# Last down thirds and output projections in two passes, latent then context columns, with each part's norm made under the pass that follows

**Profile.** The page is one execution under the profiler, slowest core; times in us unless marked ns, Lnnn a source line. Parts: engine busy times, 40 slices in busy tenths (PEclk is TensorE's granted clock), DMA queues, the critical chain, the costliest instruction groups (busy, mean ns, idle before and its releaser), DMA issues.

```text
span 3326.2 us, 43360 instructions
## 1 busy us (share of the span) xinstructions
PE 3124.7 (94%) x16548; PEld 2631.2 (79%) x16548; DVE 1545.7 (46%) x2674; ACT 830.2 (25%) x1075; POOL 223.7 (7%) x203
## 2 busy tenths in 40 slices
PE   7999999998779998999999999999997779999998
PEld 4888888877568887888888788888875557778886
DVE  2556555743473336565556522222244464343333
ACT  3211212232232222211111321221233233332223
POOL 1000000107000010000000100000015000100001
PEclk9999999999889998999999999999999889999999
DMA  6334433321002222443443122122121103323331
GB/s 195 108 115 119 120 113 118 93 68 48 10 7 60 66 78 81 126 120 108 127 120 103 56 62 65 57 63 63 52 65 47 32 11 90 96 79 98 89 96 62
DMA packets 455595, 273.30 MB, mean 82 GB/s; under 512 B 9754, under 2 KB 453828, under 8 KB 455492
## 3 DMA queue, kind: packets, MB, share of 16 engines
q1 hardware_dynamic: 454404, 268.42, 28.0%
q10 hardware_dynamic: 1088, 3.47, 0.3%
HBM read 269.77 MB, written 2.10 MB: 82 GB/s over the span
## 4 chain that ended last, share of the span: by engine, by line
PE 84%; DVE 8%; ACT 4%; issue 2%; SPq 1%; DMA 0%; DVEq 0%; ACTq 0%
PE ps L977 75%; PE ps L995 2%; PE ps L1034 2%; DVE wlo L1278 1%; DVE states L830 1%; PE ps L553 1%; DVE hlo L1366 1%; ACT whi L1152 1%; PE ps L524 1%; PE ps L515 1%; PE ps L1016 1%; DVE x L1451 1%; SPq L906 1%; DVE htmp L1356 1%; DVE macc L1293 0%
## 5 line engine op out<-in xcount | busy, mean ns | idle before, releaser
L977 PE MATMUL ps<-hhi,whi 128*128 128x512 f32 (+1 forms) x3088 | 882.3, 353 | 35.2 <-DVE wlo L1278 35.2
L977 PE MATMUL ps<-hlo,whi 128*128 128x512 f32 (+1 forms) x3088 | 875.0, 351 | 0.0
L977 PE MATMUL ps<-hhi,wlo 128*128 128x512 f32 (+1 forms) x3088 | 873.8, 350 | 0.0
L1278 DVE TENSOR_TENSOR wlo<-wraw,whi 128x1024 fp32r<-128x1024 f32 x386 | 481.2, 1248 | 713.2 <-ACT whi L1152 708.9
L1152 ACT ACTIVATE whi<-wraw 128x1024 fp32r<-128x1024 f32 x386 | 407.2, 1055 | 1057.2 <-PE ps L977 1024.6
L977 PEld LDWEIGHTS ps<-hhi,whi 128*128 128x128 f32 x3088 | 496.1, 190 | 124.4 <-DVE wlo L1278 34.8
L977 PEld LDWEIGHTS ps<-hlo,whi 128*128 128x128 f32 x3088 | 496.1, 189 | 84.3 <-issue 0.5
L977 PEld LDWEIGHTS ps<-hhi,wlo 128*128 128x128 f32 x3088 | 495.7, 189 | 84.4
L977 PE MATMUL ps<-mhi,whi 128*128 128x512 f32 (+1 forms) x1424 | 403.9, 351 | 3.0 <-DVE wlo L1278 2.7
L977 PE MATMUL ps<-mlo,whi 128*128 128x512 f32 (+1 forms) x1424 | 400.9, 349 | 0.0
L977 PE MATMUL ps<-mhi,wlo 128*128 128x512 f32 (+1 forms) x1424 | 400.7, 349 | 0.0
(11 more groups left out here) (161 smaller groups left out, 2166.8 us busy)
## 6 DMA issues: line engine op xcount, KB each, us to landing
wraw<-in_ffn_up SPq DMA_DIRECT2D x176, 512.0 KB, 3.8
modraw<-in_w_mod SPq DMA_DIRECT2D x66, 1024.0 KB, 5.2
wraw<-in_ffn_down SPq DMA_DIRECT2D x64, 512.0 KB, 3.9
wraw<-in_w_in SPq DMA_DIRECT2D x64, 512.0 KB, 4.0
wraw<-in_ffn_down SPq DMA_DIRECT2D x32, 384.0 KB, 3.4
wraw<-in_w_out SPq DMA_DIRECT2D x16, 512.0 KB, 3.9
first_mod<-in_w_mod SPq DMA_DIRECT2D x6, 1024.0 KB, 12.1
wraw<-in_w_br_pool SPq DMA_DIRECT2D x16, 256.0 KB, 2.8
```

The source lines that it names most:

```text
L977: mm = nc.tensor.matmul(o, w[:, slot, k, :], a[:, k * NT + t0:k * NT + t0 + n], start=(k == 0 and w is whi and a is hi), stop=last)
L1278: nc.vector.tensor_tensor(wlo[:, slot2], wraw[:, slot4], whi[:, slot2].bitcast(F32), ALU.subtract).then_inc(lo_split, 1)
```

**Old kernel.**

- median of 3 runs: 3329.16 us (3322.38 to 3334.05)
- profiled execution, span: 3326.2 us
- busy: PE, DVE, ACT, POOL: 94%, 46%, 25%, 7%
- PE waiting for `wlo` (VectorE) before the products: 53.4 us in 28 waits
- PE waiting for `hlo` in the first pairs: 21.7 us in 9 waits
- start to start of full-rate products, 512 and 256 columns: 0.235 us and 0.118 us
- layer 0, last down third of the first FFN, one pair with a job (638.10 to 653.06 us): 14.96 us
- `wlo` split, `whi` split of one unit: mean 1248 ns, 1055 ns
- granted TensorE clock 670 to 680 us, 684 to 690 us: 0.50, 1.00

**Reference program.**

```python
h = modulate(x, norm_w, shift, scale)          # rmsnorm(x, w) * (1 + scale) + shift
a, b = jnp.split(h @ w_up, 2, axis=-1)         # 1024 -> 2 * 2816
x = x + 0.5 * g1 * ((silu(a) * b) @ w_down)    # first FFN
yx = token_mixer(modulate(x, ...), ...)        # w_in, pooling, gated linear attention, sigmoid gates, w_out
x = x + g2 * yx
x = x + 0.5 * g3 * swiglu(modulate(x, ...), ffn2_up, ffn2_down)
# the same for the context tokens, but in layer 1 these stop after the mixer's states
return rmsnorm(x, final_norm_w)
```

**Modification.** The last down third (but not of the last FFN) and both output projections become two phases: the first does all units for the latent columns, the second for the context columns, with the weights loaded and split once in each. In layer 1, where the output projection has latent columns only, the two are the halves of these. Each part has its own sums, root, reciprocal and spread. The first part's norm is summed and spread in the second pair of the second phase, and its chunks are made from there on; the second part's is summed and spread inside the next phase's first pair. The modulation jobs leave the last down thirds: six of them move to later phases.

```diff
+LATENT_HALVES = ((0, SEQ // 2), (SEQ // 2, SEQ // 2))
...
+    def add_halves(kind, layer, ffn, halves, **more):
+
+        for half, part in enumerate(halves):
+            add(kind, layer, DC // 2, ffn, parts=(part,), half=half, **more)
+
     def add_ffn(layer, ffn, jobs):
...
     def add_ffn(layer, ffn, jobs):
+        end = layer == DEPTH - 1 and ffn == 1
+        parts = LATENT if end else BOTH
         for t, (_, n) in enumerate(THIRDS):
-            add("up", layer, n, ffn, t, jobs[2 * t])
-            add("down", layer, DC // 2, ffn, t, jobs[2 * t + 1])
+            add("up", layer, n, ffn, t, jobs[2 * t], parts=parts)
+            if t < len(THIRDS) - 1 or end:
+                add("down", layer, DC // 2, ffn, t, jobs[2 * t + 1], parts=parts)
+            else:
+                add_halves("down", layer, ffn, BOTH, third=t)
 
     left = DEPTH * MODJ - START_JOBS
     slots = [n for _, k in THIRDS for n in (k, DC // 2)]
...
             if ffn == 1:
                 add("proj", layer, 9, units=17)
-                add("gates", layer, 2 * DC)
-                add("out", layer, DC // 2)
+                add("gates", layer, 2 * DC, parts=parts_of("gates", layer))
...
-                room = n if not first else (n - 2, 4, 8, 4, 6, 4)[s]
+                room = n if not first else n - 2 if s == 0 else n
+                if s == len(slots) - 1:
+                    room = 0
...
+    def norm_parts(nxt):
+
+        return LATENT_HALVES if nxt["layer"] == DEPTH - 1 and nxt["ffn"] == 1 and nxt["kind"] == "up" else phase_parts(nxt)
...
+            def first_pair(unit, buf, parts, base, between=lambda n_pt: None, inside=lambda n_pt, k: None):
+
+                halves = parts is LATENT_HALVES
...
+                        if s == 0:
+                            inside(n_pt, k)
...
+                            o = pair_ps(buf, s, LATENT[0])[:, t0:t0 + n] if halves else pair_ps(buf, s, pt)
+                            opens, closes = (t0 == 0, t0 > 0) if halves else (t0 == 0 or s == 0, t0 == 0 or s == 1)
...
+            def norm_spread(n, parts, jobs):
+
+                pe.wait_ge(mod_done, jobs)
                 pe.wait_ge(rec_ready, n + 1)
-                for b in range(nb):
-                    mm = nc.tensor.transpose(bank(6, b * P, P), tok[:, b:b + 1].to_broadcast([P, P]), ident[:])
+                for pt in parts:
+                    for b in part_blocks(pt):
...
+            def second_half(n_ph):
+
+
+                def inside(n_pt, k):
+                    if n_ph and plan[n_ph - 1]["half"] == 1:
+                        before = plan[n_ph - 1]
+                        if (n_pt, k) == (0, 2):
+                            norm_sum(before["norm"], before["parts"])
+                        if (n_pt, k) == (0, DC - 1):
+                            a = 4 * plan[n_ph]["layer"] + (1 if plan[n_ph]["kind"] == "proj" else 3 * plan[n_ph]["ffn"])
+                            pe.wait_ge(ht_ready, h_base(a) + DC)
+                            norm_spread(before["norm"], before["parts"], jobs_before(before))
+                return inside
...
+                                if ph["half"] == 1 and 2 * i + h == 1:
+
+                                    first = plan[n_ph - 1]
+                                    if s == 0:
+                                        norm_sum(first["norm"], first["parts"])
+                                    else:
+                                        norm_spread(first["norm"], first["parts"], jobs_before(first))
...
+                                if ph["half"] == 1:
+                                    first = plan[n_ph - 1]
+                                    if 2 * i + h == 1 and s == 2:
+                                        root(first["norm"], first["parts"])
+                                    if 2 * i + h >= 2 and s == 2:
+                                        norm_chunk(ph, 2 * i + h - 2)
...
+                if ph["half"] == 1:
+                    split_hi(*second_unit(plan[n_ph + 1]))
+                    for i in range(2, DC):
+                        norm_chunk(ph, i)
+                        if i == DC - 3:
+                            root(ph["norm"], ph["parts"])
+                    for i in range(DC, 2 * DC):
+                        norm_chunk(ph, i)
...
+                            if ph["half"] == 1 and 2 * i + h == 1:
+                                first = plan[n_ph - 1]
+                                reciprocals(first["norm"], first["parts"])
...
+                                if ph["half"] == 1 and 2 * i + h == 1:
+                                    nxt, which = followed(ph)
+                                    amplitudes(nxt["layer"], which)
+                                    dve.wait_ge(bc_ready, plan[n_ph - 1]["norm"] + 1)
+                                    norm_chunk(ph, 0)
+                                if ph["half"] == 1 and 2 * i + h > 1:
+                                    norm_chunk(ph, 2 * i + h - 1)
...
+                if ph["half"] == 1:
+                    nxt, which = followed(ph)
+                    split_lo(*second_unit(nxt))
+                    for i in range(3, DC):
+                        norm_chunk(ph, i)
+                        if i == DC - 2:
+                            reciprocals(ph["norm"], ph["parts"])
+                    dve.wait_ge(bc_ready, ph["norm"] + 1)
+                    for i in range(DC, 2 * DC):
+                        norm_chunk(ph, i)
+                    if which == 1:
+
+                        nc.vector.tensor_copy(rstd[:], ps[:, 3072:3072 + NT])
+                    norm_chunk(ph, 2 * DC)
...
+            def clear_squares(n, parts):
+
+
+                at_least(pool, var_ready, n - (1 if parts[0][0] else 0))
+                t0, c = parts[0][0], sum(pt[1] for pt in parts)
```

More of the change, by code:

```diff
@@ L83, with add @@
 LATENT = ((0, SEQ),)
+LATENT_HALVES = ((0, SEQ // 2), (SEQ // 2, SEQ // 2))
 def make_plan():
     plan, unit, pair, job = [], 0, 0, START_JOBS
-    def add(kind, layer, pairs, ffn=0, third=0, jobs=0, units=None):
+    def add(kind, layer, pairs, ffn=0, third=0, jobs=0, units=None, parts=BOTH, half=None):
         nonlocal unit, pair, job
         units = 2 * pairs if units is None else units
-        plan.append(dict(kind=kind, layer=layer, ffn=ffn, third=third, unit=unit, pair=pair,
+        plan.append(dict(kind=kind, layer=layer, ffn=ffn, third=third, unit=unit, pair=pair, parts=parts, half=half,
                          pairs=pairs, units=units, job=job if plan else job - 2, jobs=jobs))
         unit, pair, job = unit + units, pair + pairs, job + jobs
+    def add_halves(kind, layer, ffn, halves, **more):
+        for half, part in enumerate(halves):
+            add(kind, layer, DC // 2, ffn, parts=(part,), half=half, **more)
     def add_ffn(layer, ffn, jobs):
+        end = layer == DEPTH - 1 and ffn == 1
+        parts = LATENT if end else BOTH
         for t, (_, n) in enumerate(THIRDS):
-            add("up", layer, n, ffn, t, jobs[2 * t])
-            add("down", layer, DC // 2, ffn, t, jobs[2 * t + 1])
+            add("up", layer, n, ffn, t, jobs[2 * t], parts=parts)
[3 more added lines that the diff above has]
+                add_halves("down", layer, ffn, BOTH, third=t)
     left = DEPTH * MODJ - START_JOBS
@@ L150, in phase_parts @@
 def phase_parts(ph):
-    if ph["layer"] == DEPTH - 1 and ph["ffn"] == 1 and ph["kind"] in ("up", "down"):
-        return LATENT
-    return parts_of(ph["kind"], ph["layer"])
+    return ph["parts"]
 def build(nc, t):
@@ L372, in segments @@
     def segments(ph):
-        if ph is plan[-1]:
+        if ph is plan[-1] or ph["half"] == 1:
             return [(a, a + 1, False) for a in range(ph["pairs"] // 2)]
@@ L408, in last_norm_out, with cond_of, part_blocks, followed @@
         return (ph["kind"] == "down" and ph["third"] == 2) or ph["kind"] == "out"
-    norm_of = {}
     for n_, ph_ in enumerate([p for p in plan if last_norm_out(p)]):
-        norm_of[(ph_["layer"], ph_["kind"], ph_["ffn"])] = n_ + 1
+        ph_["norm"] = n_ + 1
+    LAST_NORM = plan[-1]["norm"]
+    def cond_of(part):
+        return int(part[0] >= SEQ)
+    def part_blocks(part):
+        return range(part[0] // P, (part[0] + part[1]) // P)
+    def followed(ph):
+        n_ph = plan.index(ph)
+        nxt = plan[n_ph + 2 - ph["half"]]
+        return nxt, {"proj": 1}.get(nxt["kind"], 2 * nxt["ffn"])
+    def norm_parts(nxt):
+        return LATENT_HALVES if nxt["layer"] == DEPTH - 1 and nxt["ffn"] == 1 and nxt["kind"] == "up" else phase_parts(nxt)
     def m_base(l, ffn, third=0):
@@ L450, in proj_tensor @@
             if n == 0:
-                first_pair(unit, pair % 2, BOTH, h_base(4 * l + 1))
+                first_pair(unit, pair % 2, BOTH, h_base(4 * l + 1), inside=inside)
                 unit += 2
@@ L765, in proj_vector, with gla_vector @@
                 read_out()
[L767 removed]
+    def gla_vector(dve, steps, l, u0, h_step, split_gates):
         nb = blocks(l)
```

(103 more changed lines are left out.)

135 lines of the change are left out of this document (34 added, 101 removed).

**After the run.** Change in run time: +3.1%.

The kernel after takes 3432.46 us (median of 4 runs, 3430.96 to 3434.31), the kernel before 3329.61 us (median of 4, 3322.38 to 3334.05): ratio 1.0311, 95% interval 1.0291 to 1.033. It is slower, as forecast, but by 103 us instead of 22, and outside the range of 3318 to 3380 us.

A forecast was written before the change was run, and what follows sets the result against it. The prediction took the x-update, squares and splits chain to bound narrow passes: three down norms lose 27 us, output passes 1 to 3 and about 7, jobs return about 8; some 28 us slower, 22 kept, giving 3351 us, range 3318 to 3380.

The forecast's parts named there:

- The price of narrow passes: Context down passes: the chain shortens only to about 4.0 us against 2.1 us units, near 2 us lost per pair.
- the latent down pass: Latent part of a split down pass: takes 3.6 us more than its products.
- The second pair: Second pair of the second pass: waits about 3.5 us for root, table load, reciprocal and spread, plus 1.4 us of sums.
- A down norm: Each of three down norms: 15 us lost in the passes against 6 us saved, 9 us net, 27 us together.
- The output projection of layer 0: Its 8-chunk output pass, cut in two, loses 1 to 3 us net.
- that of layer 1: Layer 1's output pass, cut into latent halves of 2.8 us units, loses about 7 us.
- the sum of 28 us: Whole kernel: down norms and output passes lose, moved jobs give back; some 28 us slower, of which 22 was kept.
- The gain at the norms: Next pair starts some 4 us after the pass, held by VectorE's chunks, ends after about 26 us: 6 us saved each.
- The moved jobs: Moving six modulation jobs out of the 14.95 us down-pass pairs gives back about 8 us.
- 6 us were taken off the sum: Of some 28 us slower, 22 kept, since a latent norm under way may overlap better than counted.
- one way to a faster kernel: Half-pass splits run ahead of the chain without stall: four 10 us gains and moved jobs, about 3285 us; faster 0.15.

**Why the direction was right and the size was wrong.**

**Main cause.** The kernel is 103 us slower because the five passes that became two lose 101.6 us (279.0 to 380.6 us) while the next phase's second pair starts only 8.9 us sooner, summed over the five (a pass here is the last down third of an FFN or an output projection, cut by the change into one pass for the latent and one for the context columns, or into two latent halves). Two things make most of the loss, each shown by a run. With the splits of the second pass cut to one chunk in eight (light splits), the passes lose 35.6 us less (3386.75 us for the kernel instead of 3432.46). With the first part's norm made after the second pass instead of in it (late norm), they lose 39.0 us less (3410.45 us), and with both 79.2 us less (3374.45 us). The overlap that the change is built for loses more than it hides: 39.0 us in the passes against 18.0 us gained behind them.

**The price of narrow passes: right in mechanism.** The forecast took from the latent-only last third that a chain of x update, squares, high part and low part (3285.24 to 3290.10 us) would outlast a narrower unit. It does: TensorE's wait for split weights went from 53.4 to 101.4 us. A context pair was reckoned at a chain of 4.0 us and a unit of 2.1 us, 6.1 us, and took 6.5 and 6.8 us; with the output projection's units of 2.8 us that makes 6.8 us, and its narrow pairs took 7.2 to 7.5 us; the latent down pass was to lose 3.6 us against its 33.8 us of products and lost 5.4. The forecast had the chain right and its prices too low, by 0.4 to 0.7 us in a narrow pair and 1.8 us in a latent pass.

**The second pair: the term that failed most.** TensorE makes the first part's norm in the second pair of the second pass: it sums the squares, multiplies one unit, waits for the root and the reciprocal, spreads the result and multiplies the other unit. The forecast priced this at 1.4 us of sums, 3.5 us of waiting and spreading and full-clock products: about 9 us, or 11 with the stall that it counted for every pair. In the down thirds it took 15.6 to 16.2 us. The wait was about right (3.09 us, and 0.7 us for the spread). The sums took 5.0 us, for two reasons. Each of the 12 products with `ones` appears as two records (24 in all), as the 18 of the kernel before already did (36): 24 records took 2.6 us at the full clock, with light splits, and 1.4 us is about what 12 take. And here they ran at half clock. So did the unit after them, 0.213 us from start to start instead of 0.115, 4.0 us instead of 2.1, and most of the other unit. The granted clock had fallen to 0.50 (1.2 GHz of 2.4) at 2498.9 us, after TensorE had spent 3.17 us of the pair before waiting for a split. The Trainium skill, "TensorE: Matmul & The Clock Gate", section "Wait — 56ns, not 53.3ns?", gives the start-to-start time of a product at the lower clock as its columns divided by 1.2 GHz. For 256 columns that is an estimate of 213 ns, and the trace agrees with 0.213 us. The forecast had taken no price for a fall of the clock inside a pass, although the kernel before showed one at its norms. A fall came with either cost alone in that stage: with light splits only, the clock fell after the sums, and with the late norm only, it fell in a pass without sums. With both edits, where TensorE's waits were 1.4 us once and then 0.3 to 0.4 us, the context pass ran at clock 1.00 and took 19.8 us instead of 37.5. In layer 1's output projection of the kernel after, where the clock stayed at 1.00, the second pair took only 10.4 us against 7.1 to 7.3 us for its neighbours, with half as many sums and units of 24 products instead of 18. What the clock alone costs was not isolated by a run.

**The wait itself.** ScalarE loads a table for the root, 1.28 us, behind the split of the next weights. That split starts only at 2509.61 us, when TensorE has finished the unit, and ScalarE was idle for 6.24 us before it, although the sums were done at 2505.7 us. A root put ahead of the split was not tried. The Trainium skill, "ScalarE: Activation LUTs", section "What ACT_TABLE_LOAD costs", has 1283 ns for it, which the trace shows, and about 1380 ns more of drain, which it does not: the split ends at 2510.67 us, the load runs from 2510.68, and the root starts at 2511.97 us. With the spread put one unit later, and nothing else changed, the kernel took 3418.49 us, 14 us less.

**The sum by stage.** A down norm was to lose 9 us net; in layer 1's first FFN it lost 24.4 us in the passes and gained 3.3 behind them, 21 us net. The output projection of layer 0 was to lose 1 to 3 us and lost 13.4 (18.3 less 4.9); that of layer 1 was to lose 7 us and lost 20.4 (19.5 and 0.9). With the jobs counted apart, the sum of 28 us and the measured 103 us differ by about 27.5 us in the three down passes, 7.4 in the gain behind them, 11.4 and 13.4 at the two output projections, 11.4 in the jobs and 3.8 elsewhere.

**The gain at the norms: start right, end wrong.** The next pair was to start 4 us after the pass, and does: in layer 1's first FFN the low split of its second unit ends at 2534.00 us, 3.9 us after the pass, and its first product starts at 2534.11 us. It was to be finished about 6 us earlier each time; there the second pair started 30.3 us after the pass instead of 33.6, and over the five norms the gain is 8.9 us, or 14.6 without the job that was moved behind one of the passes, where about 30 was counted. The forecast had let VectorE's chunks hold the whole first pair. In the latent part TensorE holds it: it works without a wait from 2534.11 to 2548 us, with 12 products at 0.43 us from start to start (5.25 us; about 2.8 us at the full-clock rate), 1.5 us of sums of the second part and 30 products at 0.233 us. The spread of the second part stands in its queue behind all these, before the last latent chunk, and VectorE, done with the latent chunks at 2542.8 us, waits 5.57 us for it before it can make the first context chunk:

```profile
2542.06 0.74 DVE L1424 SCALAR_TENSOR_TENSOR hlo<-htmp,modv,hhi 128x512 fp32r<-128x512 f32 x1
2548.37 0.48 DVE L1414 SCALAR_TENSOR_TENSOR htmp<-x,amul,ps 128x256 f32<-128x256 f32 x1 [5.57 <-PE ps L1059]
```

From there VectorE's context chunks set the pace as before. The half clock is thus about 2.4 of the 5.57 us, and the place of the spread behind TensorE's own products and sums the rest. These are rows of the trace after; no run isolated this point.

**The moved jobs: a gain forecast, a loss measured.** Six jobs out of the down passes were to return 8 us. Before, the passes with four and two jobs were 6.4 and 2.4 us longer than the one without (58.7 and 54.7 against 52.3 us), 8.8 us together. All six now lie in the first up phase of layer 1. Five make it 6.5 us longer from its second pair on (125.4 instead of 118.9 us), and the first costs 5.7 us between its first and second pair, where TensorE waits 5.17 us for VectorE's accumulation. That is 12.2 us for 8.8: the move costs about 3 us. The forecast had counted what the jobs cost where they were and nothing for where they went.

**The range.** 6 us were taken off the sum in the hope that a norm under way overlaps better than counted; the runs show the opposite. The forecast named one way to a faster kernel, about 3285 us with splits that run ahead of the chain so that nothing stalls. TensorE's wait for split weights nearly doubled instead.

**Not settled.** With both edits the kernel is still 46.5 us slower than before. Its passes are 22.4 us longer than those of before, which also held the six jobs, and the stretches behind them are 13.7 us longer (177.5 against 163.8 us), 5.7 us of it the moved job. In layer 1's first FFN the latent pass took 39.3 us and the context pass 19.8 us for products that took 52.3 us together; the latent pass keeps full splits and shows a pair period of 9.7 us against 8.5 us of products. That this is the same chain was not tried alone.

**What to carry to other kernels.**

Before a pass is cut in two to hide a serial step, work out the smallest unit's time and compare it with everything that must be redone per unit (here a high and a low split, 1.05 and 1.25 us in a chain of about 4 us, against 2.1 us of products). A step hidden in a pass that is itself stalling is paid at the stalled pass's prices: its waits are TensorE's waits, and idle time there came with a lower clock for the products around it. Place such a step behind the last unit that can run without it: the spread put one unit later made the kernel 14 us faster. A spread that another engine waits for may in turn belong as early in TensorE's queue as its input allows; the 5.57 us wait suggests it, but no run tried it.

**What the runs showed that was not expected.**

- Tiny products at half clock are not cheap: 12 sums of one column appear as 24 records and take 5.0 us (2500.55 to 2505.53 us; 2.6 us at the full clock), more than twice a whole context unit of 18 products at full clock, 2.1 us.
- A product of 256 columns keeps its own weight load hidden even alone: start to start 0.113 to 0.118 us in the context pass at full clock, half of the 0.235 us of 512 columns. Narrow products were not the price of the narrow pass.
- The two costs were nearly additive (35.6 and 39.0 us alone, 79.2 us together), though both act on the same chain of waits.
